# Gate, group norm and first loads of the last stage placed inside the last mixing iteration

## The chip, the cores and the metric

The kernel runs on the 8 cores of one Trainium2 chip, in one launch. Every core executes the same program on its own window of the input. Each core has a TensorE (PE, matmuls), a VectorE (DVE), a ScalarE (ACT), a GpSimd (POOL) and a SyncE (SP, which here only issues loads), and 16 DMA engines that serve the loads which SP and ACT issue. The metric is the device time of the slowest core in microseconds (us). Before the change it is 928.55 us, the median of three runs.

## The reference

One block of a streaming encoder: three sub-layers, each with a norm before and after it. Only the first touches the change.

```python
h = rms_norm(x, g_pre_mix)
proj = h @ w_in
y_a = rwkv7_time_mix(p_rwkv, ...)      # scan over the tokens, then the lines below
y_b = chunk_attention(q, k, v, rel_bias)
mixed = sigmoid(z_ga) * (y_a @ w_branch_a) + sigmoid(z_gb) * (y_b @ w_branch_b)
x = x + rms_norm(mixed @ w_out, g_post_mix)
...                                    # cross-attention, then a SwiGLU feed-forward

# the end of rwkv7_time_mix: 16 heads of 64
g = sigmoid(zg) @ gate_up
y = wkv7_scan(...)
mu = mean(y, axis=-1)
var = mean(square(y - mu), axis=-1)
y = ((y - mu) * rsqrt(var + GROUP_NORM_EPS)) * lnx_w + lnx_b
bonus = sum(r * k * bonus_scale, axis=-1) * v
out = (y + bonus) * g
```

## The kernel before

Each core owns 128 tokens and works on a window of 1024. The program has three blocks: `norm_phase`, `mix_phase`, `tail_phase`. A block ends on all engines before the next begins.

**mix_phase** goes through ten iterations (i = 0 to 9) of 18 slots. Iterations 0 to 7 project a pair of heads, 1 to 8 make the scan's chunk maps of the pair before, and 2 to 9 run the state tree of the pair before that. The order on PE is written by hand in tables (`PE_SCAN`, `PE_STATE`, `PE_LAST` and others), and DVE, ACT and POOL walk the same slots. In iteration 9, the last, PE has the tree (`h0`, `h1`, `g1` up to `h5`), whose every step waits for a short DVE operation of `state`, and sixteen units of `y_b @ w_branch_b` (`wb0` to `wb15`, two of them to a weight buffer in `b_homes`) as filler between the steps. At slot 12 come `yv` and `Y`, the scan's output for the last pair of heads (L850, L858), which ACT copies to `y_tok` (L1017). In all earlier iterations ACT has copied the other fourteen heads. `l1` and `l2`, at the end of iteration 8, make the gate's input `sgate`. SP issues all loads of this block in the order written; its last is the unit for `k_cm` (L561).

**tail_phase** starts with loads. SP issues the weight units u0, u1, ... of 512 KB into a ring of 9 (L1465): eight units `wa` (`w_branch_a`), eight `wo` (`w_out`), `cq`, `co`, then the feed-forward. ACT issues `gup` (the gate's weights, 1024 KB, L1661), the rows `ROW_LNB` and `ROW_LNW`, then, behind its first four `split`s, the own tokens `x` and three more gain rows, and two last rows (L1615). A gain row is one row of 4 KB sent to all 128 partitions, 512 KB in SBUF.

Each unit is split before use: ACT rounds it to a high part (L1624), DVE subtracts for the low part (L1732), and PE multiplies three times (L1492, L1493, L1494). ACT and DVE keep strict program order, so a split whose unit has not landed holds everything behind it. In order the stage is: DVE's group norm (`gn`, L1773 to L1789) with ACT's two small functions in it; PE's gate matmuls (L1522, L1523); POOL's bonus product and `ROW_LNB` addition (L1901, L1904); the gating (L1793); the transposes of `y` (L1514), ACT's and DVE's high and low halves; the `wa` matmuls; `merge(0)` and `merge(1)` (L1808, L1810), which mix both branches; the transposes of the merged rows; the `wo` matmuls. Ahead of `merge(0)` DVE computes `x_gained` (L1803), which waits for rows. Between the two merges it makes the low parts of u8 and u9, and behind them it has `both_gains` (L1815).

## Time and profile before

| | |
|---|---|
| three runs | 924.82, 928.55, 934.43 us; median 928.55 |
| the profiled execution | 924.38 us |
| its span, slowest core (core 6) | 922.3 us |
| spans of the eight cores | 903.3 to 922.3 us |
| busy on core 6 | PE 849.3 us (92%), DVE 529.6, ACT 436.9, POOL 214.6 |
| the chain that ended last, lines of the last stage | PE L1492, L1493, L1494 4% each; loads of gain rows 2%; loads of weight units 2% |

The span runs from the first to the last instruction of a core, and the execution's own time has about 2 us around it. Busy time is an average over stages, so the change is read in a timeline of the stretch it touches: from about 690 us, where the last iteration begins on core 6, to about 760 us, where the `wo` matmuls start.
### The profile page before, as it was taken

What the parts mean: (1) busy time and instruction counts of PE and PEld (TensorE: products, weight loads), DVE (VectorE), ACT (ScalarE), POOL (GpSimd) and SP (SyncE); (2) the same over time, 40 slices, a digit from 0 to 9 for tenths busy, and PEclk for the clock granted to TensorE, in tenths of its full rate; (3) what the DMA queues carried; (4) which work ended last, traced back from release to release, by engine and by line L of the source; (5) the groups of instructions that cost most, each with busy time, mean ns of one, the idle gap of its engine ahead of it and who ended that gap; (6) DMA issues with size and microseconds to landing.
All of it is one profiled execution on the core that took longest, in us unless ns stands there. A gap on an engine that the chain in (4) does not pass through costs nothing. (4 is left out here: it accounts for less than half of the span.)

```text
span 922.3 us, 20576 instructions; the slowest of 8 cores (903.3 to 922.3 us)
## 1 busy us (share of the span) xinstructions
PE 849.3 (92%) x8834; PEld 692.3 (75%) x8834; DVE 529.6 (57%) x1067; ACT 436.9 (47%) x673; POOL 214.6 (23%) x98
## 2 busy tenths in 40 slices
PE   2699899999999999999999999999969379899997
PEld 2578679879879878878878878856865157589986
DVE  3612584684674765467468468355011485578886
ACT  5435464454355355356355346344110234377775
POOL 0323625324414513511811811600000200100000
PEclk9899999999999999999999999999999677878888
DMA  8332222112212212212211220363460895379994
GB/s 251 82 115 84 75 72 90 53 56 82 75 55 82 77 55 81 77 55 61 91 61 50 60 72 24 111 241 121 136 213 18 263 316 211 117 242 334 317 339 164
DMA packets 37945, 117.06 MB, mean 127 GB/s; under 512 B 4032, under 2 KB 5072, under 8 KB 37728
## 3 DMA queue, kind: packets, MB, share of 16 engines
q1 hardware_dynamic: 31504, 101.07, 33.6%
q10 hardware_dynamic: 6352, 14.69, 5.0%
q8 instruction: 70, 1.15, 0.6%
q14 instruction: 19, 0.16, 0.1%
HBM read 115.17 MB, written 5.82 MB: 131 GB/s over the span
## 5 line engine op out<-in xcount | busy, mean ns | idle before, releaser
L660 PE MATMUL banks<-act_hi,w_hi 128*128 128x512 f32 (+1 forms) x528 | 201.7, 382 | 6.9 <-PEq L230 6.3
L661 PE MATMUL banks<-act_lo,w_hi 128*128 128x512 f32 (+1 forms) x528 | 187.3, 355 | 0.0
L662 PE MATMUL banks<-act_hi,w_lo 128*128 128x512 f32 (+1 forms) x528 | 186.8, 354 | 0.0
L593 POOL TENSOR_TENSOR w_lo<-w_raw,w_hi 128x1024 fp32r<-128x1024 f32 x31 | 74.3, 2398 | 256.5 <-ACT w_hi L959 256.5
L660 PEld LDWEIGHTS banks<-act_hi,w_hi 128*128 128x128 f32 x528 | 100.1, 190 | 31.8 <-issue 18.1
L1732 DVE TENSOR_TENSOR tail_w_low<-tail_w_ring,tail_w_high 128x704 fp32r<-128x704 f32 (+1 forms) x102 | 101.0, 1014 | 18.4 <-ACT tail_w_high L1624 17.9
L662 PEld LDWEIGHTS banks<-act_hi,w_lo 128*128 128x128 f32 x528 | 100.3, 190 | 12.0
L661 PEld LDWEIGHTS banks<-act_lo,w_hi 128*128 128x128 f32 x528 | 100.5, 190 | 11.0 <-issue 1.9
L1624 ACT ACTIVATE tail_w_high<-tail_w_ring 128x704 fp32r<-128x704 f32 (+1 forms) x102 | 89.5, 890 | 38.4 <-PE banks L1494 30.0
L1267 DVE TENSOR_TENSOR lane_products<-a_lanes,inverse_lanes 128x126 f32<-128x126 f32 (+22 forms) x248 | 75.7, 305 | 6.6
L1269 DVE TENSOR_TENSOR inverse_lanes<-inverse_lanes,lane_products 128x126 f32<-128x126 f32 (+22 forms) x248 | 63.7, 257 | 8.5
L1492 PE MATMUL banks<-tail_w_high,tail_act_high 128*128 128x352 f32 (+1 forms) x160 | 61.5, 384 | 2.7 <-DVE tail_act_low L1744 1.9
L1307 DVE TENSOR_TENSOR kt_tok<-kt_tok,banks 128x1024 f32<-128x1024 f32 x8 | 9.8, 1222 | 93.7 <-PE banks L679 93.7
L1493 PE MATMUL banks<-tail_w_high,tail_act_low 128*128 128x352 f32 (+1 forms) x160 | 60.2, 376 | 0.0
L1494 PE MATMUL banks<-tail_w_low,tail_act_high 128*128 128x352 f32 (+1 forms) x160 | 59.8, 373 | 0.0
L612 POOL TENSOR_TENSOR bt<-gates,mem_v 128x1024 f32<-128x1024 f32 x8 | 19.4, 2426 | 101.3 <-DVE gates L1244 101.3
L1492 PEld LDWEIGHTS banks<-tail_w_high,tail_act_high 128*128 128x128 f32 x160 | 35.7, 223 | 5.8 <-DVE tail_act_low L1744 3.0
L708 PE MATMUL banks<-h_own,w_raw 128*128 128x129 f32 (+1 forms) x288 | 36.1, 278 | 2.4 <-DVE sig_gate L1180 1.7
L1494 PEld LDWEIGHTS banks<-tail_w_low,tail_act_high 128*128 128x128 f32 x160 | 35.8, 224 | 1.7
L1493 PEld LDWEIGHTS banks<-tail_w_high,tail_act_low 128*128 128x128 f32 x160 | 35.9, 224 | 1.5
L708 PEld LDWEIGHTS banks<-h_own,w_raw 128*128 128x128 f32 x288 | 33.8, 191 | 3.3 <-DVE sig_gate L1180 2.1
L1066 ACT ACTIVATE att_v<-banks 128x320 f32<-128x320 f32 x16 | 6.1, 435 | 62.4 <-PE banks L662 62.4
(312 smaller groups left out, 1624.9 us busy)
## 6 DMA issues: line engine op xcount, KB each, us to landing
w_raw<-in_wblocks SPq DMA_DIRECT2D x59, 512.0 KB, 3.6
tail_w_ring<-in_units SPq DMA_DIRECT2D x46, 512.0 KB, 10.4
tail_w_ring<-in_ffn_units SPq DMA_DIRECT2D x64, 352.0 KB, 5.8
bias_scratch<-ext_scratch SPq DMA_DIRECT2D x8, 640.0 KB
bias<-bias_scratch ACTq DMA_DIRECT2D x8, 640.0 KB, 4.1
x_tok<-in_x_win SPq DMA_DIRECT2D x8, 512.0 KB, 12.5
w_raw<-in_mix_units SPq DMA_DIRECT2D x8, 512.0 KB, 4.5
tail_gain_rows<-in_g_rows ACTq DMA_DIRECT2D x7, 512.0 KB, 14.8
```

What stands on the lines that cost most here:

```text
L593: tt(wlo[:, n % SPLITS], loaded(pool, *SPLIT_BLOCKS[n]), whi[:, n % SPLITS].bitcast(F32), ALU.subtract).then_inc(w_lo, 1)
L660: mm(to, whi[:, s, kt], e.hi[:, kt, cols], start=kt == 0, stop=False)
L661: mm(to, whi[:, s, kt], e.lo[:, kt, cols], start=False, stop=False)
L662: last = mm(to, wlo[:, s, kt], e.hi[:, kt, cols], start=False, stop=kt == KT - 1)
L708: last = mm(banks[0][:, tokens], w[:, kt], e.h_own[:, kt, tokens], start=kt == 0, stop=kt == KT - 1)
L1267: tt(W, each(A_lane[:, s, s + 1:], pairs), row, ALU.mult).then_inc(inv, 1)
L1269: tt(T_lane[:, s + 1:, 0:pairs], T_lane[:, s + 1:, 0:pairs], W, ALU.subtract).then_inc(inv, 1)
L1492: mm(to, hi, w_high, start=kt == first, stop=False)
L1493: mm(to, lo, w_high, start=False, stop=False)
L1494: last = mm(to, hi, w_low, start=False, stop=kt == last_kt)
L1624: go(whi[:, k % SPLIT_RING, 0:width_of(u)], ring[:, u % RING, 0:width_of(u)], ACT.Copy).then_inc(w_hi, 1)
L1732: tt(wlo[:, k % SPLIT_RING, part], ring[:, u % RING, part], whi[:, k % SPLIT_RING, part].bitcast(F32), ALU.subtract).then_inc(w_lo, 1)
```

## The change

The gate, the group norm and the bonus move from `tail_phase` into iteration 9 of `mix_phase`. The group norm is cut in two: part 0 is the fourteen heads (896 columns) that iteration 8 has finished, part 1 the last two (128 columns). Buffers of the scan that iteration 8 used last take the data: `kq_tok` and `f_rows` the rows `ROW_LNB` and `ROW_LNW`, `inverse` and `b_lower` the gate's weights, `kt_tok` the own tokens `x`, `v_tok` and `h_own` two gain rows. The raw and split weight buffers of the mixing (`w_raw`, `w_hi`, `w_lo`, two slots each) become slots of the last stage's ring, so that u0 and u1 are loaded and split in iteration 9.

```diff
-PE_LAST = {n: [f"wb{n}"] for n in range(3)}
-PE_LAST.update({3 + n: [f"wb{2 * n + 3}", f"wb{2 * n + 4}"] for n in range(4)})
-PE_LAST.update({7 + n: [f"wb{11 + n}"] for n in range(5)})
+PE_LAST = {n: [f"wb{n}"] for n in range(12)}
+PE_LAST.update({13: ["wb12", "wb13"], 14: ["gate"], 15: ["wb14", "wb15"]})
+VEC_LAST = {0: ["sum", "mean", "center"], 1: ["square"], 3: ["var"], 5: ["scale"], 7: ["gain"], 9: ["add"]}
...
@@ mix_phase, SP, behind its last load
+        product_done(sp, "QE", PAIRS)
+        sp.dma_start(e.kq_tok[:], gain_row_of(e, ROW_LNB)).then_inc(e.ln_in, 16)
+        sp.dma_start(e.f_rows[:], gain_row_of(e, ROW_LNW)).then_inc(e.ln_in, 16)
+        sp.dma_start(e.inverse[:], d["gate_up2"][:, 0]).then_inc(e.gup_in, 16)
+        sp.dma_start(e.b_lower[:], d["gate_up2"][:, 1]).then_inc(e.gup_in, 16)
+        for u, name in enumerate(("l1", "l2")):
+            product_done(sp, name, PAIRS)
+            sp.dma_start(raw_slot(e, u), d["units"][u]).then_inc(e.u_in[u], 16)
+        sp.dma_start(pre_cross, gain_row_of(e, ROW_PRE_CROSS)).then_inc(e.gains_in, 16)
+        sp.wait_ge(odd_mm, PAIRS)
+        sp.dma_start(e.kt_tok[:], d["x_win"][OWN:, :]).then_inc(e.x_in, 16)
+        sp.dma_start(e.v_tok[:], gain_row_of(e, ROW_POST_MIX)).then_inc(e.gains_in, 16)
@@ mix_phase, POOL, at its end
+        for part in range(2):
+            pool.wait_ge(yv_mm, PAIRS - 1 + part)
...
+            tt(heads(own_v), heads(own_v), bonus, ALU.mult).then_inc(bonus_made, 1)
+            pool.wait_ge(e.ln_in, 32)
...
+            tt(own_v, own_v, e.kq_tok[:, of_pairs[part]], ALU.add).then_inc(bonus_made, 1)
@@ mix_phase, ACT, iteration 9
+                if i == LAST and slot == 4:
+                    group_factor(0)
                 if slot == 12 and i >= 2:
                     scan("Y", i)
+                if i == LAST and slot == 13:
+                    unit_high(0)
+                    group_factor(1)
+                    unit_high(1)
@@ mix_phase, DVE, behind the tree
+        for name in GN_STEPS[:GN_STEPS.index("var") + 1]:
+            group_norm(1, name)
+        gated(0)
+        for name in GN_STEPS[GN_STEPS.index("var") + 1:]:
+            group_norm(1, name)
+        gated(1)
+        for u in range(SPLITS):
+            unit_low(u)
@@ tail_phase, SP
-            for u in range(N_UNITS):
+            for u in range(SPLITS, N_UNITS):
@@ tail_phase, ACT
-            act.dma_start(gup[:], d["gate_up2"]).then_inc(gup_in, 16)
-            load_rows((ROW_LNB, ROW_LNW), rows_in)
...
-            act.dma_start(x[:], d["x_win"][OWN:, :]).then_inc(x_in, 16)
-            load_rows((ROW_POST_MIX, ROW_PRE_CROSS, ROW_POST_CROSS), rows_in2)
-            high_of(span(0, D), yT_mm, 0, yT_copied)
-            act.wait_ge(y_gated, 2)
-            load_rows(range(ROW_PLACES, GAIN_ROWS), rows_in3)
+            high_of(span(0, D), yT_mm, 0, yT_copied)
+            for k in range(SPLITS, SPLIT_RING):
+                split(k)
+            for n in (ROW_POST_CROSS, ROW_PRE_FFN, ROW_POST_FFN):
+                act.dma_start(rows[n], gain_row_of(e, n)).then_inc(rows_in, 16)
@@ tail_phase, DVE
-            tt(x_gained[:], x[:], gain_row(ROW_PRE_CROSS), ALU.mult).then_inc(gains_own, 1)
...
             merge(0)
             used("wa", (4, 5))
             merge(1)
-            tt(both_gains[:], gain_row(ROW_POST_MIX), gain_row(ROW_PRE_CROSS), ALU.mult).then_inc(gains_own, 1)
             low_of(span(0, D), mT_copied, 0, mT_lo)
             used("wa", (6, 7))
             used("wo", range(4))
+            vec.wait_ge(e.gains_in, 32)
+            tt(both_gains[:], rows[ROW_POST_MIX], rows[ROW_PRE_CROSS], ALU.mult).then_inc(gains_own, 1)
+            vec.wait_ge(e.x_in, 16)
+            tt(x_gained[:], x[:], rows[ROW_PRE_CROSS], ALU.mult).then_inc(gains_own, 1)
```

How the order of instructions moves, at three places. First PE, from the late steps of the tree (`chunk_add,chunk_map` and `state,chunk_map`) to the transposes of `y_tok` in the last stage. The rows with `att_out` are the `wb` units, one instruction to a unit; `v_own,own_v_rows` and `state,own_state_rows` are `yv` and `Y`. Before:

```order
L695 MATMUL banks<-v_cm,att_out 128x512 x2
L680 MATMUL banks<-chunk_add,chunk_map 64x64 x2
L695 MATMUL banks<-bias,att_out 128x512 x2
L680 MATMUL banks<-state,chunk_map 64x64 x2
L695 MATMUL banks<-k_cm,att_out 128x512 x2
L850 MATMUL banks<-v_own,own_v_rows 64x64 x4
L858 MATMUL banks<-state,own_state_rows 64x64 x4
L208 UNCONDITIONAL_BRANCH
L1475 UNCONDITIONAL_BRANCH
L1522 MATMUL banks<-tail_ffn_hidden,sig_gate 128x512
```

And now:

```order
L741 MATMUL banks<-state,chunk_map 64x64 x2
L763 MATMUL banks<-v_cm,att_out 128x512 x2
L918 MATMUL banks<-v_own,own_v_rows 64x64 x4
L926 MATMUL banks<-state,own_state_rows 64x64 x4
L763 MATMUL banks<-bias,att_out 128x512 x2
L756 MATMUL banks<-inverse,sig_gate 128x512
L757 MATMUL banks<-b_lower,sig_gate 128x512
L756 MATMUL banks<-inverse,sig_gate 128x512
L757 MATMUL banks<-b_lower,sig_gate 128x512
L763 MATMUL banks<-k_cm,att_out 128x512 x2
L215 UNCONDITIONAL_BRANCH
```

Four `wb` units have moved from before `Y` to behind it, and the four gate matmuls stand between them, ahead of the block's end. Second DVE in the last iteration, now, from the tree's first operations to its last and on to the block's end:

```order
L1361 TENSOR_TENSOR probs<-y_tok 128x896
L1278 TENSOR_TENSOR chunk_add<-banks,chunk_decay 128x3x64
...
L1292 TENSOR_SCALAR state<-banks,chunk_decay 128x64
L1372 TENSOR_TENSOR y_tok<-y_tok,v_own 128x896
L1294 SCALAR_TENSOR_TENSOR state<-banks,chunk_decay,chunk_add 128x64
...
L1380 TENSOR_TENSOR y_tok<-banks,y_tok 128x512
L1380 TENSOR_TENSOR y_tok<-banks,y_tok 128x384
...
L1380 TENSOR_TENSOR y_tok<-banks,y_tok 128x128
L1385 TENSOR_TENSOR w_lo<-w_raw,w_hi 128x1024 x2
```

Before, these tree operations stood alone, and nothing followed the last of them (L1205) in the block; now a wide operation stands ahead of each step's, and part 1, the gating and two low parts follow. Third SP, now, from its last load for the mixing to the first ones of the last stage:

```order
L601 DMA k_cm<-in_mix_units 128x1024
L624 DMA kq_tok<-in_g_rows 128x1024
L625 DMA f_rows<-in_g_rows 128x1024
L626 DMA inverse<-in_gate_up 128x1024
L627 DMA b_lower<-in_gate_up 128x1024
L630 DMA w_raw<-in_units 128x1024 x2
L631 DMA h_own<-in_g_rows 128x1024
L633 DMA kt_tok<-in_x_win 128x1024
L634 DMA v_tok<-in_g_rows 128x1024
L215 UNCONDITIONAL_BRANCH
L1592 UNCONDITIONAL_BRANCH
L1605 DMA tail_w_ring<-in_units 128x1024 x7
```

Nine loads of 512 KB are issued ahead of the block's end that stood behind it, the gate's weights as two.

## Rows read from the trace of the kernel before

**Rows 1.** Spans and mean granted clock of two cores of one die
```profile
core 4: 914.4 us, clock 0.967
core 6: 922.3 us, clock 0.942
```

**Rows 2.** Timeline of PE on core 6, end of mixing to the wo matmuls
```profile
712.76 1.98 PE L695 MATMUL banks<-k_cm,att_out 128*128 128x512 f32 x4
714.67 0.45 PE L850 MATMUL banks<-v_own,own_v_rows 64*64 64x64 f32 x8
715.19 0.34 PE L858 MATMUL banks<-state,own_state_rows 64*64 64x64 f32 x8
724.56 2.08 PE L1522 MATMUL banks<-tail_ffn_hidden,sig_gate 128*128 128x512 f32 x2 [9.02 <-DMA tail_ffn_hidden<-in_gate_up]
...
737.41 1.97 PE L1514 MATMUL banks<-consts,y_tok 128*128 128x128 f32 x8 [4.78 <-DVE y_tok L1793]
739.94 0.80 PE L1492 MATMUL banks<-tail_w_high,tail_act_high 128*128 128x512 f32 x1 [0.56 <-DVE tail_act_low L1744]
...
760.42 0.80 PE L1492 MATMUL banks<-tail_w_high,tail_act_high 128*128 128x512 f32 x1 [0.62 <-DVE tail_act_low L1744]
```

**Rows 3.** Timeline of DVE on core 6, 695 to 759 us
```profile
695.80 0.35 DVE L1180 SCALAR_TENSOR_TENSOR sig_gate<-banks,par,sig_gate 128x128 f32<-128x128 f32 x1 [2.54 <-ACT sig_gate L1137]
...
700.32 0.28 DVE L1192 TENSOR_TENSOR chunk_map<-banks,chunk_decay 128x128 f32<-128x128 f32 x1
...
716.61 1.22 DVE L1773 TENSOR_REDUCE tail_group_stats<-y_tok 128x16 f32<-128x1024 f32 x1 [0.29 <-issue]
717.86 0.25 DVE L1775 TENSOR_SCALAR tail_group_stats<-tail_group_stats 128x16 f32<-128x16 f32 x1
...
731.87 1.23 DVE L1786 TENSOR_TENSOR y_tok<-y_tok,tail_gain_rows 128x1024 f32<-128x1024 f32 x1 [8.09 <-DMA tail_gain_rows<-in_g_rows]
...
736.67 1.29 DVE L1793 TENSOR_TENSOR y_tok<-banks,y_tok 128x512 f32<-128x512 f32 x2
...
752.48 1.23 DVE L1803 TENSOR_TENSOR tail_x_gained<-tail_x_own,tail_gain_rows 128x1024 f32<-128x1024 f32 x1 [2.60 <-DMA tail_gain_rows<-in_g_rows]
...
754.95 2.35 DVE L1732 TENSOR_TENSOR tail_w_low<-tail_w_ring,tail_w_high 128x1024 fp32r<-128x1024 f32 x2
...
757.94 0.69 DVE L1810 TENSOR_TENSOR tail_merged<-tail_merged,gates 128x512 f32<-128x512 f32 x1
```

**Rows 4.** Timeline of ACT on core 6; ACTq is its loads being issued
```profile
715.61 0.28 ACT L1017 ACTIVATE y_tok<-banks 128x128 f32<-128x128 f32 x1 [19.11 <-PE banks L858]
...
723.92 1.06 ACT L1624 ACTIVATE tail_w_high<-tail_w_ring 128x1024 fp32r<-128x1024 f32 x1 [1.39 <-DMA tail_w_ring<-in_units]
...
733.32 1.06 ACT L1624 ACTIVATE tail_w_high<-tail_w_ring 128x1024 fp32r<-128x1024 f32 x1 [1.21 <-DMA tail_w_ring<-in_units]
...
750.64 1.06 ACT L1624 ACTIVATE tail_w_high<-tail_w_ring 128x1024 fp32r<-128x1024 f32 x1 [0.72 <-DMA tail_w_ring<-in_units]
```

**Rows 5.** Timeline of POOL on core 6, all of it between 690 and 762 us
```profile
716.18 1.90 POOL L1901 TENSOR_TENSOR tail_merged<-v_own,bonus 128x1024 f32<-128x1024 f32 x1 [120.55 <-POOLq L208]
731.92 3.39 POOL L1904 TENSOR_TENSOR tail_merged<-tail_merged,tail_gain_rows 128x1024 f32<-128x1024 f32 x1 [13.84 <-DMA tail_gain_rows<-in_g_rows]
```

**Rows 6.** Windows of core 6: busy us and counts, PEclk, DMA share, GB/s
```profile
740.00:753.00 13.00, 13.00 (x48) 10.56 (x48) 10.35 (x11) 6.39 (x7) 0.00 (x0) 0.81 0.95 322
840.00:860.00 20.00, 20.00 (x114) 19.95 (x113) 17.72 (x23) 15.49 (x22) 0.00 (x0) 0.81 1.01 341
```

**Rows 7.** Timeline of SP's queue on core 6: its last load of the mixing
```profile
689.76 0.33 SPq L561 DMA_DIRECT2D k_cm<-in_mix_units  x1
```

**Rows 8.** The page's loads by line: count, size, median us to landing
```profile
w_raw<-in_wblocks SPq DMA_DIRECT2D x59, 512.0 KB, 3.6
```

**Rows 9.** The page's costliest groups: POOL's subtraction, busy us and mean ns
```profile
L593 POOL TENSOR_TENSOR w_lo<-w_raw,w_hi 128x1024 fp32r<-128x1024 f32 x31 | 74.3, 2398 | 256.5 <-ACT w_hi L959 256.5
```

**Rows 10.** Timeline of PE on core 4: its first wo matmul
```profile
762.47 0.79 PE L1492 MATMUL banks<-tail_w_high,tail_act_high 128*128 128x512 f32 x1 [0.62 <-DVE tail_act_low L1744]
```

**Rows 11.** Windows of core 4, columns as in rows 6
```profile
840.00:880.00 40.00, 36.97 (x218) 34.03 (x216) 33.67 (x43) 31.61 (x44) 0.00 (x0) 1.00 1.00 332
```

More of the change, by code:

```diff
@@ L690, in step @@
                 last.then_inc(done if part == PARTS[product] - 1 else g_used, 1)
+            elif name == "gate":
+                pe.wait_ge(e.gup_in, 32)
+                pe.wait_ge(sg_made, 2)
+                for h in range(2):
+                    mm(banks[h], e.sgate[:, 0], e.inverse[:, hs[h]], start=True, stop=False)
+                    last = mm(banks[h], e.sgate[0:32, 1], e.b_lower[0:32, hs[h]], start=False, stop=True)
+                last.then_inc(done, 1)
             elif product == "wb":
@@ L1484, in unit @@
                     for n, kt in enumerate(kts):
[L1485 removed]
+                        last = mm(to, lhs(kt), raw_slot(e, u)[:, n * width:(n + 1) * width], start=kt == first, stop=kt == last_kt)
                 else:
@@ L1518, in _ @@
             place = lambda kt: (ahi[:, kt], alo[:, kt])
-            pe.wait_ge(gup_in, 16)
-            for h in range(2):
-                mm(e.ps[h], e.sgate[:, 0], gup[:, 0, half(h)], start=True, stop=False)
-                last = mm(e.ps[h], e.sgate[0:32, 1], gup[0:32, 1, half(h)], start=False, stop=True)
-            last.then_inc(gate_mm, 1)
-            transposed(e.y_tok, y_gated, 0, yT_mm)
+            transposed(e.y_tok, None, 0, yT_mm)
             gemm("wa", 2, place, KT, yT_lo)
@@ L1611, in _ @@
             go = nc.scalar.activation
-            def load_rows(rows, done):
-                for n in rows:
-                    act.dma_start(rowg[:, n % ROW_PLACES], bass.AP(tensor=d["g_rows"].tensor, offset=n * D, ap=[[0, P], [1, D]])).then_inc(done, 16)
             def split(k):
@@ L1758, in gained_half @@
             def gained_half(bank, row, h):
-                tt(mixed[:, half(h)], span(bank + h, HALF), gain_row(row)[:, half(h)], ALU.mult).then_inc(gained_u, 1)
+                tt(mixed[:, half(h)], span(bank + h, HALF), rows[row][:, half(h)], ALU.mult).then_inc(gained_u, 1)
             def residual(n):
```

194 lines of the change are left out of this document (117 added, 77 removed).

## The prediction

> **What bounds the kernel now.** I read the cores first. Core 6 sets the time; core 4 of the same die is 7.9 us shorter at a higher mean clock [rows 1]. Then I followed PE on core 6. It works without a gap up to `yv` and `Y`, which end at 715.5, stands 9.02 us until the gate's weights have landed, does the gate, and starts the transposes of `y` at 737.41, the `wa` matmuls at 739.94 and the `wo` matmuls at 760.42 [rows 2]. So between Y and `wo` lie 44.9 us, with 13 us of `wa` in them [rows 6]. DVE shows what is waited for: its first norm operation starts at 716.61, then it stands 8.09 us for the row `ROW_LNW`, and at 752.48, with `wa` nearly over, it waits again for rows, ahead of both merges [rows 3]. ACT waits for weight units: u0 starts at 723.92, u3 at 733.32, u9 at 750.64, each released by its load [rows 4]. The DMA engines were busy 95% of 740 to 753 at 322 GB/s [rows 6]. The stretch is bound by loads that can only start when the mixing block ends, and the chain norm, bonus, gate stands behind them.
>
> **The change part by part.** All times are on core 6's clock.
>
> *Y comes earlier.* Four `wb` units go behind Y. Two units are 1.98 us [rows 2], about 1.9 at their pace, so Y ends 3.8 us earlier, at 711.7, if the tree keeps up. DVE's queue now has a wide norm operation ahead of each tree operation. A 1024-wide one is 1.22 to 1.23 us [rows 3], so one of 896 columns about 1.07. The first four (1.07 + 0.25 + 1.07 + 1.07) can start when `sgate` is done at 696.15 and end at 699.7; the tree's first operations end now at 700.60 [rows 3], and 0.5 us later then. After that PE has two `wb` units (1.9 us) between steps and DVE one wide and one to three short operations, at most 1.07 + 0.7. I cost this at nothing; cover is almost used up, and each place where it is not enough delays PE, with Y behind it.
>
> *The loads in the last iteration.* SP's last mixing load goes out at 689.76 [rows 7]; nine of 512 KB (0.524 MB) follow by 699. Alone one lands in 3.6 us [rows 8], and at 322 GB/s each further one takes 1.63 us. Of the first five (`k_cm` and four) the last lands at 689.8 + 3.6 + 6.5 = 699.9. The rows are wanted at about 705, the gate's weights at 713.6. Even at half the rate the last of them lands at 706.4. Hidden. `k_cm`, first of the ten, is wanted only behind Y.
>
> *POOL.* The bonus product and the addition, 1.90 and 3.39 us for 1024 columns [rows 5], become 1.7 and 3.0; part 0 ends at about 699.9 + 3.0 = 702.9, and DVE wants it at 707.5. Part 1 is an eighth of that, behind `yv`. Hidden by 4 us.
>
> *From Y to the block's end.* ACT copies Y (0.28 us [rows 4]); DVE's five small operations (0.25 each [rows 3]) end near 713.8. PE: two `wb` units to 713.6, the gate to 717.4, two units to 719.3. The gate is four matmuls, eight records like four units: 3.8 us at the clock it has there, where it took 8 us cold (2.08 for two records [rows 2]). DVE waits for the gate: 717.4 + 1.15 for 896 gated columns (1.29 for 1024) + 4 x 0.3 + 2.35 for the low parts of u0 and u1 [rows 3] = 722.2. The next block starts 0.3 us after the last instruction (715.89 to 716.18 [rows 4, 5]): 722.5, where it was 716.2. That is 6.3 us later, with norm, gate and two splits done.
>
> *To `wa`.* The transposes start at once, and from there to the first `wa` matmul it is 2.5 us as now (737.41 to 739.94 [rows 2]): 725.0, **14.9 us earlier**.
>
> *From `wa` to `wo`.* Not all of that is kept. `merge(1)` on DVE and the high parts of the merged rows on ACT stand behind the splits of u8 and u9, in program order. u2 to u9 are issued from 722.5, and the three rows on ACT's queue go out when u3 has landed. Loads on the two queues are served together: from 716.2 to 733.3 ACT's two rows and 1 MB of weights landed beside u0 to u3, 2.1 MB each [rows 3, 4]. So u9 waits for its own eight and all three rows: 722.5 + 3.6 + 10 x 1.63 = 742.4. Then ACT 1.06 (743.5), DVE 1.2 for the low part (744.7), the two operations of `merge(1)` at 0.69 each (746.1) and 1.1 for the transposes under which DVE's low part lies: `wo` at 747.2 for 760.42. `both_gains`, 1.2 us of DVE between `merge(1)` and the low part, and the wait for rows at 752.48 are gone from this path. Both go behind the `wo` splits, where PE is busy for 14 us. **Sum: 13.2 us earlier.** `wa` itself would be over at 738.1.
>
> *Behind that* all is as before: the same units in the same order, PE or loads as bound. At worst the loads bind to the end. Then it counts that their stream starts 6.3 us later and carries nine loads less (14.7 us): 8.4 us gained. That is the lower bound of a gain with no new wait.
>
> So the profiled execution, 924.4 us, goes to 911.2. The median of three, 928.55, is 4.2 above it; I give the forecast on its scale: **915.4 us**.
>
> **The rivals.**
>
> *A. The three rows don't hold up u9* (their loads come behind units issued before them). u9 then lands at 722.5 + 3.6 + 7 x 1.63 = 737.5, and `wo` starts at 742.3: 18.1 us gained, 910.4 us. Against it stand the loads of two queues landing side by side [rows 3, 4]. 14%.
>
> *B. Loads bind to the end.* 8.4 us gained, 920.1. For it: core 4 had its loads busy at 1.00 and PE only 36.97 of 40 us in the feed-forward [rows 11]. Against: core 6, which sets the time, had PE busy 20.00 of 20 [rows 6]. 15%.
>
> *C. The tree is held up.* If cover fails at four of DVE's wide operations, Y comes 4 x 1.1 = 4.4 us later: 8.8 us gained, 919.7. POOL's addition now runs beside DVE's two-input operations in the tree. It took 3.39 us where POOL's subtraction of the same size takes 2.40 [rows 5, 9], while DVE's operation beside it kept its 1.23 [rows 3]; so POOL pays, 1 us, and it has 4. 8%. The Trainium skill (GPSIMD Engine Reference, the row on SBUF interfaces in its table) has POOL share them with VectorE, with contention when VectorE reads two SBUF inputs. By that rule DVE could pay too, and C would be the likelier; the trace agrees only as to POOL.
>
> *D. The clock takes it back, and more.* In the feed-forward core 6 had a granted clock of 0.81 and core 4 of 1.00 [rows 6, 11], and from its first `wo` matmul to its end core 6 takes 161.9 us and core 4 151.9 [rows 1, 2, 10]. Dense matmuls that reach 0.81 earlier than now take 0.235 us more per us. A change that takes waits of PE away could bring that level on earlier. It has to come 56 us earlier to eat the 13.2 us, and 95 us earlier, inside the mixing, to make the kernel 1% slower, 938 us. Nothing in the mixing changes before 696, so this would need other cores' work to count. 6%, of that 3% slower by over 1%. The Trainium skill (TensorE: Matmul & The Clock Gate, Part 1) has a whole die held at 13/16 while several of its cores run dense matmuls; by that rule D would be likelier, and the trace, with 0.81 and 1.00 on one die, agrees only with the level.
>
> *E. It does not do what it says:* a load or wait in the last iteration holds the block's end back until what was a wait behind it is one before it, about nothing gained, 928. It takes loads 13 us late, and by the sum above they have 4 to 13 us to spare. 5%.
>
> **How the numbers follow.** The forecast, A excluded, with 10.5 to 16 us gained, has 52%: 912.5 to 918. A has 14, B 15, C 8, D 6, E 5. The bounds of the sum are 8.4 and 18.1 us, and the median of three itself lies up to 4 us from the runs' ends, so the range is 907 to 922 us; it leaves out D, E and the tails of A and B. About 1% (9.3 us) is what a measurement of this kernel can tell from no change. Faster by over 1% are the forecast, A and half of B and C with what lies near them, less some spread: 79%. Within 1% are the rest of B and C, E and half of D: 18%. Slower: 3%.
>
> **What would show it.** In the profile after: Y's matmuls end 3.8 us nearer to the tree's first step; the gate's records are about 0.5 us apart, not 1.0; the first transposes of `y_tok` come 11 us after Y; `wa` starts 2.5 us behind them; ACT waits for the loads of u2 to u9 and `merge(1)` comes right behind the low part of u9, with PE idle 5 us or more ahead of it. If PE goes from `wa` to `wo` in 3 us, A holds. If DVE's tree operations start late against PE's, it is C; if POOL's addition waits for rows beyond 705, E. Wrong would be the sum if the block's end came later than 724, or if the splits behind it cost PE a wait within `wa`, which I take to be at most what u9 costs anyway.

## The result and the profile after

Over twenty executions of each on one chip the kernel before had a median of 930.55 us and the changed kernel 923.98 us. The ratio is 0.9935, with a 95% interval of 0.9913 to 0.9957: 6 us faster, where 13.2 us, a ratio of 0.986, had been forecast, and the time lies above the range of 907 to 922 us. Some executions of most kernels run at a lower clock and take several per cent longer; the medians here and below count them, while the ratios and the counts of core spans leave them out, so the two can differ a little. The profiled execution of the changed kernel took 927.7 us, more than the one before it (924.38). Three later comparisons, each on a chip of its own, gave 0.9889, 0.9916 and 0.9901, so the gain is 6 to 10 us.

Spans and mean granted clock of two cores of the changed kernel; the slowest is now core 4 [rows 1]:

```profile
core 4: 925.8 us, clock 0.947
core 6: 909.1 us, clock 0.953
```

Core 6 against core 6 is 13.2 us shorter, which is the number of the sum; why that says little is told further down. PE on core 6 of the changed kernel, in the columns of [rows 2]:

```profile
711.10 0.34 PE L926 MATMUL banks<-state,own_state_rows 64*64 64x64 f32 x8
...
713.19 1.02 PE L756 MATMUL banks<-inverse,sig_gate 128*128 128x512 f32 x2
...
716.25 1.12 PE L757 MATMUL banks<-b_lower,sig_gate 32*128 32x512 f32 x2
717.30 1.98 PE L763 MATMUL banks<-k_cm,att_out 128*128 128x512 f32 x4
722.41 1.94 PE L1654 MATMUL banks<-consts,y_tok 128*128 128x128 f32 x8 [3.12 <-PEq L215]
724.91 0.79 PE L1632 MATMUL banks<-w_hi,tail_act_high 128*128 128x512 f32 x1 [0.56 <-DVE tail_act_low L1863]
...
741.18 0.60 PE L1654 MATMUL banks<-consts,tail_merged 128*128 128x128 f32 x4
747.14 1.11 PE L1654 MATMUL banks<-consts,tail_merged 128*128 128x128 f32 x4 [5.36 <-DVE tail_merged L1901]
747.91 0.78 PE L1632 MATMUL banks<-w_hi,tail_act_high 128*128 128x512 f32 x1
```

Y starts at 711.10 for 715.19, the gate takes 4.1 us, the transposes of `y_tok` start at 722.41 for 737.41, `wa` at 724.91 for 739.94 and `wo` at 747.91 for 760.42. DVE on the same core:

```profile
706.80 1.08 DVE L1372 TENSOR_TENSOR y_tok<-y_tok,v_own 128x896 f32<-128x896 f32 x1
708.78 0.28 DVE L1294 SCALAR_TENSOR_TENSOR state<-banks,chunk_decay,chunk_add 128x64 f32<-128x64 f32 x1 [0.89 <-PE banks L741]
...
717.41 1.16 DVE L1380 TENSOR_TENSOR y_tok<-banks,y_tok 128x512 f32<-128x512 f32 x2 [4.13 <-PE banks L757]
...
744.53 1.23 DVE L1851 TENSOR_TENSOR w_lo<-w_raw,w_hi 128x1024 fp32r<-128x1024 f32 x1 [1.84 <-ACT w_hi L1753]
745.67 0.68 DVE L1899 TENSOR_TENSOR tail_merged<-banks,gates 128x512 f32<-128x512 f32 x1
746.39 0.69 DVE L1901 TENSOR_TENSOR tail_merged<-tail_merged,gates 128x512 f32<-128x512 f32 x1
```

The waits of [rows 3], 8.09 us for a row and 2.60 us for another ahead of the merges, are gone. DVE's wide norm operations lie in the tree, and it still waits for PE there (0.89 us ahead of the second row), while PE stands idle for less than 0.1 us in all between the first steps of the tree and Y, so the tree isn't held up. The last two splits before `merge(1)`, u8 and u9, wait for their loads, on ACT:

```profile
740.38 1.06 ACT L1753 ACTIVATE w_hi<-tail_w_ring 128x1024 fp32r<-128x1024 f32 x1 [2.01 <-DMA tail_w_ring<-in_units]
743.44 1.06 ACT L1753 ACTIVATE w_hi<-w_raw 128x1024 fp32r<-128x1024 f32 x1 [2.01 <-DMA w_raw<-in_units]
```

Two windows of core 6 (columns as in [rows 6]), and two of core 4:

```profile
735.00:748.00 13.00, 5.07 (x23) 3.48 (x22) 8.09 (x9) 3.68 (x5) 0.00 (x0) 0.93 0.99 307
840.00:860.00 20.00, 20.00 (x115) 19.92 (x114) 17.38 (x23) 15.45 (x23) 0.00 (x0) 0.81 0.98 319
```

```profile
660.00:680.00 20.00, 19.93 (x208) 16.49 (x207) 0.69 (x1) 1.81 (x5) 1.69 (x1) 0.81 0.29 95
840.00:860.00 20.00, 19.16 (x121) 18.45 (x120) 16.96 (x22) 15.61 (x22) 0.00 (x0) 1.00 1.01 326
```

In the last 13 us before `wo` core 6 has PE busy for 5.07 us and the DMA engines for 0.99 of the time. Core 4 ran at 0.81 inside the mixing, at 660 us, where core 4 of before had 1.00. Its PE shows what came of it: the tree's second step, then the transposes of the merged rows:

```profile
708.99 1.17 PE L741 MATMUL banks<-chunk_add,chunk_map 64*64 64x64 f32 x28 [0.15 <-PE banks L857]
...
759.28 0.70 PE L1654 MATMUL banks<-consts,tail_merged 128*128 128x128 f32 x4
766.37 1.12 PE L1654 MATMUL banks<-consts,tail_merged 128*128 128x128 f32 x4 [6.39 <-DVE tail_merged L1901]
```

In the profiled execution before, the same step of the tree (its first matmuls on `chunk_add`, "the tree" from here on) started between 690.4 and 699.8 us on the eight cores; now between 694.8 and 709.0. So one core met the sum and the slowest did not. Three theories came of it, which the expectations below name by their letters. **K:** the clock gives the gain back, 0.81 on more cores. **L:** loads between `wa` and the end give it back. **M**, formed after k4: the mixing ahead of the last iteration has become slower, by the new places of its tiles in SBUF.

### The profile page after: what moved, and what is told of

Its sections match the earlier page's. It is cut to its first block and busy times, and to the rows that moved or that the text cites. A ratio compares the mean times of both kernels' runs of the same rounds, so it can differ in the third digit from the quotient of the medians.

```text
span 925.8 us, 20596 instructions; the slowest of 8 cores (903.2 to 925.8 us)
## 1 busy us (share of the span) xinstructions
PE 856.4 (93%) x8834; PEld 690.2 (75%) x8834; DVE 529.3 (57%) x1076; ACT 437.5 (47%) x675; POOL 212.6 (23%) x100
## 5 line engine op out<-in xcount | busy, mean ns | idle before, releaser
L1851 DVE TENSOR_TENSOR tail_w_low<-tail_w_ring,tail_w_high 128x704 fp32r<-128x704 f32 (+1 forms) x40 | 39.8, 1006 | 11.8 <-ACT tail_w_high L1753 11.3
L1851 DVE TENSOR_TENSOR w_lo<-tail_w_ring,w_hi 128x704 fp32r<-128x704 f32 (+1 forms) x38 | 37.6, 1010 | 12.4 <-ACT w_hi L1753 11.9
L1753 ACT ACTIVATE tail_w_high<-tail_w_ring 128x704 fp32r<-128x704 f32 (+1 forms) x40 | 35.2, 884 | 14.8 <-DMA tail_w_ring<-in_units 7.9
L776 PE MATMUL banks<-h_own,w_raw 128*128 128x129 f32 (+1 forms) x288 | 39.2, 292 | 2.6 <-DVE sig_gate L1269 1.7
L1753 ACT ACTIVATE w_hi<-tail_w_ring 128x704 fp32r<-128x704 f32 (+1 forms) x38 | 33.5, 888 | 15.3 <-DMA tail_w_ring<-in_units 10.4
L776 PEld LDWEIGHTS banks<-h_own,w_raw 128*128 128x128 f32 x288 | 36.7, 204 | 3.8 <-DVE sig_gate L1269 2.2
L1632 PE MATMUL banks<-w_hi,tail_act_high 128*128 128x352 f32 (+1 forms) x80 | 31.8, 397 | 7.5 <-DVE w_lo L1851 5.7
L1027 ACT ACTIVATE w_hi<-w_raw 128x1024 fp32r<-128x1024 f32 x31 | 32.8, 1058 | 2.2 <-DMA w_raw<-in_wblocks 2.2
L1046 ACT ACTIVATE probs<-probs,att_less_max 128x640 f32<-128x640 f32 x16 | 13.1, 821 | 41.6 <-DVEq L1308 41.6
L1632 PE MATMUL banks<-tail_w_high,tail_act_high 128*128 128x352 f32 (+1 forms) x80 | 28.2, 352 | 1.5 <-DVE tail_w_low L1851 1.5
## 6 DMA issues: line engine op xcount, KB each, us to landing
tail_w_ring<-in_units SPq DMA_DIRECT2D x34, 512.0 KB, 10.8
w_raw<-in_units SPq DMA_DIRECT2D x12, 512.0 KB, 10.6
```

Source lines behind the costliest of these rows:

```text
L776: last = mm(banks[0][:, tokens], w[:, kt], e.h_own[:, kt, tokens], start=kt == 0, stop=kt == KT - 1)
L1027: go(whi[:, n % SPLITS], loaded(act, *SPLIT_BLOCKS[n]), ACT.Copy).then_inc(w_hi, 1)
L1632: mm(to, hi, w_high, start=kt == first, stop=False)
L1753: go(high_slot(e, k)[:, 0:width_of(u)], raw_slot(e, u)[:, 0:width_of(u)], ACT.Copy).then_inc(w_hi, 1)
L1851: tt(low_slot(e, k)[:, part], raw_slot(e, u)[:, part], high_slot(e, k)[:, part].bitcast(F32), ALU.subtract).then_inc(w_lo, 1)
```

## The experiments

All times are medians beside the kernel before on the same chip. From each profile I also counted PE's matmul records: the time from the first to the 6901st (all of the mixing up to about 590 us, in which no instruction is changed), mean over the eight cores, and the time from the tree's start to the first `wo` matmul, mean over the cores that had no 0.81 before `wo`. "Core spans" are the spans of the single cores in all executions of a comparison.

| kernel | us | before | ratio, 95% | 6900 matmuls | tree to `wo` |
|---|---|---|---|---|---|
| before, profiled | | | | 574.0 | 61.4 |
| changed, k1 | 916.18 | 925.34 | 0.9889 (0.9833 to 0.9945) | 576.4 | 51.3 |
| changed, k15 | 912.99 | 920.48 | 0.9916 (0.9891 to 0.9941) | 576.3 | 51.9 |
| changed, k18 | 915.86 | 925.26 | 0.9901 (0.9866 to 0.9936) | 575.7 | 51.2 |
| k2, rows late | 914.13 | 925.34 | 0.9872 (0.9816 to 0.9929) | 575.7 | 45.7 |
| k3, zero activations in before | 928.66 | 925.34 | 1.0003 (0.9966 to 1.0039) | 574.0 | 62.0 |
| k4, zero activations in changed | 921.66 | 925.34 | 0.9983 (0.9954 to 1.0012) | 576.9 | 52.0 |
| k5, places in before | 924.98 | 924.11 | 1.005 (1.0005 to 1.0095) | 576.0 | 61.4 |
| k6, wider `eps` | 919.56 | 924.11 | 0.991 (0.9856 to 0.9963) | 576.1 | 51.6 |
| k7, `wb` before Y | 916.69 | 924.11 | 0.9962 (0.9926 to 0.9999) | 575.6 | 52.8 |
| k8, wider `eps`, rows late | 913.96 | 924.11 | 0.9891 (0.9843 to 0.9939) | 577.2 | 46.0 |
| k9, weights first, in before | 925.69 | 926.28 | one execution | 577.1 | 61.7 |
| k10, six tiles first, in before | 925.43 | 926.28 | one execution | 573.8 | 61.6 |
| k11, widest `eps` | 917.93 | 926.28 | 0.9901 (0.9863 to 0.9939) | 576.5 | 50.8 |
| k12, widest `eps`, rows late | 913.72 | 926.28 | 0.9843 (0.9801 to 0.9886) | 577.1 | 45.7 |
| k13, weights at the end | 912.81 | 920.48 | 0.9913 (0.9884 to 0.9942) | 576.1 | 50.9 |
| k14, weights at the end, rows late | 910.05 | 920.48 | 0.9882 (0.9857 to 0.9907) | 576.8 | 46.1 |
| k16, places kept | 908.09 | 925.26 | 0.9849 (0.9812 to 0.9886) | 573.9 | 51.4 |
| k17, kept and rows late | 908.67 | 925.26 | 0.9855 (0.981 to 0.9901) | 574.4 | 46.5 |

**The changed kernel again (k1).**

> The changed kernel again, in five rounds beside the kernel before. Theory K (clock): the change is worth some 10 to 13 us on a core at an equal granted clock, and the rest is taken by a granted clock of 0.81 on more cores or for longer; cores of the two kernels with the same mean clock then differ by 10 to 13 us in span, and the mean clock over all cores is lower in the changed kernel. Theory L (loads): the gain is given back to loads between `wa` and the end; cores with the same mean clock then differ by 6 us or less, and the mean clocks are alike. Both expect 922 to 926 us for about 930.

9 us faster. Cores with a mean clock of 0.965 or more took 902.7 us for 909.1 of before, and those below 0.96 took 913.4 for 919.7: 6.4 and 6.3 us. By the expectation that is L's figure. But K expected a lower clock in the changed kernel, and here it was higher (0.81 on 2 of 8 cores in the profile; 6 of 40 core spans with a mean clock below 0.96, for 54 of 136 of before). And the mean clock is a poor yardstick here, as the change itself takes out time at 0.50. Core spans below 0.96 are 10.6 us longer than the others, so an execution that has one is slowed by it: the slowest core was one of them in 16 of 17 executions of before and in 2 of 5 of the changed kernel.

**The three rows late (k2).**

```diff
             for k in range(SPLITS, SPLIT_RING):
                 split(k)
-            for n in (ROW_POST_CROSS, ROW_PRE_FFN, ROW_POST_FFN):
-                act.dma_start(rows[n], gain_row_of(e, n)).then_inc(rows_in, 16)
...
+            for n in (ROW_POST_CROSS, ROW_PRE_FFN, ROW_POST_FFN):
+                act.dma_start(rows[n], gain_row_of(e, n)).then_inc(rows_in, 16)
```

> The changed kernel with ACT's three gain rows issued behind the copy of the first half of `cT` and no longer behind the split of u3. Only their place in time is changed. L expects u9 to land up to 5 us earlier, the gap of PE ahead of the transposes of the merged rows to go, `wo` to start up to 5 us earlier and the time to fall by 3 to 5 us, to about 920. K expects the same earlier `wo`, but the tail behind it longer by most of that, since its start stands at 0.81 anyway on the slowest cores: 922 to 924. If the rows are served behind the weights already (rival A), nothing moves: 924.

The transposes of the merged rows, by PE of core 1, first in k1, then in k2. The wait ahead of the second four falls from 6.01 to 1.52 us on this core, and from 5.7 to 2.5 us on the mean:

```profile
735.42 0.60 PE L1654 MATMUL banks<-consts,tail_merged 128*128 128x128 f32 x4
742.03 1.11 PE L1654 MATMUL banks<-consts,tail_merged 128*128 128x128 f32 x4 [6.01 <-DVE tail_merged L1901]
```

```profile
735.50 0.60 PE L1654 MATMUL banks<-consts,tail_merged 128*128 128x128 f32 x4
737.61 0.66 PE L1654 MATMUL banks<-consts,tail_merged 128*128 128x128 f32 x4 [1.52 <-DVE tail_merged L1901]
```

So the rows did hold u9 up, and rival A is out for the changed kernel. Of the 5.6 us in front of `wo` 1.9 come back behind it (155.1 us from `wo` to the end, for 153.2 in k1, on cores with no 0.81), in the cross attention and ahead of the feed-forward. The mean core is 3.1 us shorter (901.2 for 904.3); in the median it is 2 us, inside the interval. The four later pairs that differ in the rows alone (k6 and k8, k11 and k12, k13 and k14, k16 and k17) agree: 4.8 to 5.6 us from the tree to `wo`.

**Zero activations in both kernels (k3, k4).**

```diff
-                nc.vector.tensor_scalar(xb[:, i], xb[:, i], st[:, 0, i:i + 1], None, ALU.mult).then_inc(x_normed, 1)
+                nc.vector.tensor_scalar(xb[:, i], xb[:, i], st[:, 0, i:i + 1], 0.0, ALU.mult, ALU.mult).then_inc(x_normed, 1)
...
-                    go(wide(ahi)[:, half(h)], src[:, half(h)], ACT.Copy).then_inc(done, 1)
+                    go(wide(ahi)[:, half(h)], src[:, half(h)], ACT.Copy, scale=0.0).then_inc(done, 1)
```

(and the low parts of the last stage multiplied by these zeros)

> The kernel before with its activations multiplied by zero where they are normed and where the last stage splits them, so that nearly every matmul multiplies zeros; the instructions and their sizes are the same. Under K, if the granted clock depends on what the matmuls multiply, it is 1.00 on all cores and the time falls to what a core at 1.00 takes: 910 to 915 us. If the clock depends only on how many matmuls run, nothing changes: 930 us, with cores at 0.81 in the last stage.

> The changed kernel with the same zero activations as the run before it. If those keep the clock at 1.00, K expects the full gain between these two: 10 to 13 us (898 to 903 us); L expects 6 us or less, since loads don't depend on the data. If the clock is as with real data, about 924 us and nothing is told apart.

928.66 us before and 921.66 changed, beside 925.34: 7 us, but their ratios to the kernel before (1.0003 and 0.9983) differ by 0.2% only, so the size of the gain is not settled by this pair. The granted clock did not go to 1.00: six of the eight cores of k3 had 0.81 for a time, so 0.81 does not need real activations. Two windows of k3, cores 0 and 6:

```profile
660.00:680.00 20.00, 17.38 (x183) 14.50 (x181) 0.00 (x0) 3.83 (x8) 0.00 (x0) 0.81 0.45 150
```

```profile
840.00:860.00 20.00, 20.00 (x115) 19.92 (x114) 17.37 (x23) 15.41 (x23) 0.00 (x0) 0.81 1.01 325
```

These profiles also show that the tree comes later, and M came of that: on cores with no 0.81 up to there it started at 695.6 us on the mean in the kernel before and at 695.7 in k3, but at 699.3 in the changed kernel's first profile, 698.7 in k1 and 698.3 in k4.

**The new places in the kernel before (k5).**

```diff
+            e.w_raw = e.sb("w_raw", [P, RAWS, KT, P], ctx=mix)
+            e.w_hi, e.w_lo = (e.sb(n, [P, SPLITS, KT, P], F32R, mix) for n in ("w_hi", "w_lo"))
+            e.inverse, e.b_lower, e.f_rows, e.kt_tok, e.kq_tok, e.v_tok = (e.sb(n, [P, D], ctx=mix) for n in ("inverse", "b_lower", "f_rows", "kt_tok", "kq_tok", "v_tok"))
+            e.eps_place = e.sb("eps_place", [P, 2], ctx=mix)
             e.par = e.sb("par", [P, Q_N], ctx=mix)
             e.hi = e.sb("act_hi", [P, KT, SEQ], F32R, mix)
             e.lo = e.sb("act_lo", [P, KT, SEQ], F32R, mix)
-            e.w_raw = e.sb("w_raw", [P, RAWS, KT, P], ctx=mix)
-            e.w_hi, e.w_lo = (e.sb(n, [P, SPLITS, KT, P], F32R, mix) for n in ("w_hi", "w_lo"))
```

(`eps_place` stands for the place of `eps`. The six tiles are also taken out of the mixing's own list, which changes no instruction.)

> The kernel before, its instructions and their order unchanged, with the tiles of the mixing at the places in SBUF that the changed kernel gives them (`w_raw`, `w_hi`, `w_lo`, the six token-major tiles and 8 bytes for `eps` ahead of `par`, `act_hi` and `act_lo`). In the changed kernel the tree of the last iteration starts some 3 us later than in the kernel before on cores at a clock of 1.00 (698.5 for 695.7), and matmuls between 45 and 66 us are 0.233 us apart for 0.227, though no instruction there is changed. Theory M (places in memory): this kernel shows both, and is 3 us slower than the kernel before. If the cause is another (order of instructions, semaphores, the cores' common loads), it is like the kernel before: 0 us, matmuls 0.227 us apart.

Three matmuls in a row on core 1, in the kernel before and in k5. They start 0.22 or 0.23 us apart in the one and 0.23 or 0.24 in the other, on the same operands and with no wait:

```profile
50.17 0.39 PE L660 MATMUL banks<-act_hi,w_hi 128*128 128x512 f32 x1
50.39 0.39 PE L661 MATMUL banks<-act_lo,w_hi 128*128 128x512 f32 x1
50.62 0.39 PE L662 MATMUL banks<-act_hi,w_lo 128*128 128x512 f32 x1
```

```profile
50.20 0.39 PE L662 MATMUL banks<-act_hi,w_hi 128*128 128x512 f32 x1
50.44 0.39 PE L663 MATMUL banks<-act_lo,w_hi 128*128 128x512 f32 x1
50.67 0.39 PE L664 MATMUL banks<-act_hi,w_lo 128*128 128x512 f32 x1
```

574.0 became 576.0 us, and the kernel 0.5% slower (0.05 to 0.95%). M holds: the same instructions in the same order lose 2 us by the places of their tiles alone. The expected 3 us are not all there: the tree started at 696.9 us for 695.9, and cores at 0.965 and more took 912.2 us for 909.6.

**Width of `eps` (k6, k8, k11, k12).**

```diff
-        e.eps = e.sb("eps", [P, 2])
+        e.eps = e.sb("eps", [P, 16])
```

> The changed kernel with `eps` 64 bytes wide and no longer 8, so that `par`, `act_hi`, `act_lo` and all tiles behind them lie 56 bytes further. Under M, if what counts is how the tiles stand to 64 bytes, as they did in the kernel before, the matmuls at 45 to 66 us are 0.227 us apart again, the tree starts about 3 us earlier and the kernel gains 3 us: about 911 to 921 where the changed one takes 914 to 924. If only distances between tiles count, or M is wrong: no change.

> The changed kernel with the three rows issued late (as in the run with late rows) and `eps` 64 bytes wide. If the two effects are apart from each other they add: wa to wo 18 us for 23.6, and the tree 3 us earlier if M holds by 64 bytes; 5 to 7 us less than the changed kernel on the mean core. If M does not hold, as the run with late rows: 3 us less on the mean core.

> The changed kernel with `eps` 1716 bytes wide, so that `w_hi` and `act_hi` lie a multiple of 2048 bytes apart; it was a multiple of 4096 in the kernel before and is 340 bytes off one in the changed kernel. If PE's weight loads and its moving reads collide by their distance, the matmuls at 45 to 66 us are 0.227 us apart again (45.1 us from the 23rd to the 194th), the tree starts 2 to 3 us earlier, and the kernel gains as much. If not, 46.1 us and no change.

> The changed kernel with both: tiles a multiple of 2048 bytes apart, and the three rows issued late. With late rows alone the mean core was 901.2 us for 904.3 and the median 914.1 for 916.2. If the distance counts, another 2 to 3 us less: about 911. If not, as with late rows alone.

(k11 and k12 have 429 for 16; k8 and k12 also have the late rows.) 576.1, 577.2, 576.5 and 577.1 us for the 6900 matmuls: neither of these distances, by 64 or by 2048 bytes, gives the speed back. The times go with the rest: 919.56 and 917.93 without late rows (before 924.11, 926.28), 913.96 and 913.72 with them.

**The `wb` units before Y (k7).**

```diff
-PE_LAST = {n: [f"wb{n}"] for n in range(12)}
-PE_LAST.update({13: ["wb12", "wb13"], 14: ["gate"], 15: ["wb14", "wb15"]})
+PE_LAST = {n: [f"wb{n}"] for n in range(3)}
+PE_LAST.update({3 + n: [f"wb{2 * n + 3}", f"wb{2 * n + 4}"] for n in range(4)})
+PE_LAST.update({7 + n: [f"wb{11 + n}"] for n in range(5)})
+PE_LAST.update({14: ["gate"]})
```

> The changed kernel with the sixteen `wb` units at the slots that they had in the kernel before, all ahead of Y; only the gate stays behind Y. My step on Y: Y ends 3.4 to 3.8 us later; the two `wb` units between Y and the gate are gone, so the gate ends 1.9 us later, and the two behind the gate were hidden, so the first transposes and `wo` come 1.5 to 2 us later: 1.5 to 2 us slower than the changed kernel. If loads of u2 to u9 set when `wo` starts, the same, since they too start when the block ends. If the gain were in moving Y alone, 3.8 us slower.

PE of core 1 in k7, Y and the first transposes, and then the same in k1:

```profile
712.80 0.34 PE L928 MATMUL banks<-state,own_state_rows 64*64 64x64 f32 x8
...
722.39 1.94 PE L1656 MATMUL banks<-consts,y_tok 128*128 128x128 f32 x8 [5.03 <-PEq L217]
```

```profile
708.66 0.34 PE L926 MATMUL banks<-state,own_state_rows 64*64 64x64 f32 x8
...
719.96 1.94 PE L1654 MATMUL banks<-consts,y_tok 128*128 128x128 f32 x8 [3.12 <-PEq L215]
```

From the tree to Y it is 17.0 us for 13.6, from Y to the transposes 9.6 for 11.3: of the 3.4 us by which Y moved, 1.7 reach the transposes. So moving Y works as the prediction said, and is worth half of what Y moves.

**Which tiles (k9, k10).** k9 is k5 with only the first two added lines, k10 k5 with only the third and fourth.

> The kernel before with only `w_raw`, `w_hi` and `w_lo` moved ahead of `par`, `act_hi` and `act_lo`; the six token-major tiles stay where they were. What is read is PE alone: the time from its 23rd to its 194th matmul (45.1 us in the kernel before, 46.1 with all places of the changed kernel) and from its first to the 6901st (574.0 and 576.0). If the order of the weights and the activations in memory, or the 332 bytes of `par` now between them, makes PE's reads collide: 46.1 and about 576. If the six tiles do it: 45.1 and 574.

> The kernel before with the six token-major tiles and 8 bytes moved ahead of `par`, and the weights behind `act_lo` as before. The counterpart of the run with the weights first: 45.1 us from the 23rd to the 194th matmul if the weights' place counts, 46.1 if the six tiles' place does; the rest of the 2 us (574.0 to 576.0 for 6900 matmuls) goes with one or the other.

577.1 us with the weights ahead of the activations, 573.8 with the six tiles there. So it is the places of `par`, the activations and the weights against each other, and not the six tiles. The stretch from the 23rd to the 194th matmul, by which the expectations meant to tell them apart, took 45.5 us in both, since it holds waits of other lengths too. The steps alone, from one start to the next where they are 0.20 to 0.26 us, do tell: in this stretch their mean over the eight cores is 0.227 us in before, k3, k10, k16 and k17, and 0.232 to 0.234 us in all fifteen other profiles, the first changed one and k9 among them.

**The weights elsewhere in the changed kernel (k13, k14).**

```diff
...
-        e.w_raw = e.sb("w_raw", [P, RAWS, KT, P])
-        e.w_hi, e.w_lo = (e.sb(n, [P, SPLITS, KT, P], F32R) for n in ("w_hi", "w_lo"))
+        e.w_lo, e.w_hi = (e.sb(n, [P, SPLITS, KT, P], F32R, side="right") for n in ("w_lo", "w_hi"))
+        e.w_raw = e.sb("w_raw", [P, RAWS, KT, P], side="right")
```

> The changed kernel with `w_raw`, `w_hi` and `w_lo` at the upper end of SBUF, behind the activations, where they still outlive the mixing; the six token-major tiles stay ahead of `par`. If it is the weights lying ahead of the activations that costs, the first 6901 matmuls take 574 us again and not 576.5, the tree starts 2.5 us earlier, and the kernel gains 2 to 3 us on the mean core. If it is the exact distance of before (72 KB) that counts, 576 to 577 and no change.

> The same places, and the three gain rows issued late. The two gains should add: 574 us for the first 6901 matmuls, 18 us from wa to wo, 5 to 6 us less than the changed kernel on the mean core, near 911 us. If the places don't help, as late rows alone, 3 us less.

> The changed kernel on the same chip, to compare with: 576.5 us for the first 6901 matmuls, 23 to 24 us from wa to wo, 6 to 10 us less than the kernel before.

(`side="right"` takes the places from the upper end of SBUF; k14 also has the late rows.) 576.1 and 576.8 us: behind the activations is not enough, and k13's ratio is that of k15 (0.9913 and 0.9916). k15 is worth more than the control that it was meant to be. On this chip not one of the 88 core spans of before and 48 of the changed kernel shows a mean clock below 0.96, and no core of k15's profile has 0.81 at any time. Two cores of k15, its slowest and its fastest:

```profile
core 1: 909.2 us, clock 0.975
core 2: 899.7 us, clock 0.981
```

With cores like these the change still brings 7.5 us and not 13, so K is out as the reason here. It is not out for all of the spread between the chips. In the twenty executions of the result 76 of the changed kernel's 112 core spans were below 0.96, and the slowest core in each counted execution was one of them; it gained 6 us. Where such cores were rarer in the changed kernel (6 of 40 in k1, 15 of 56 in k18) it gained 9 to 10. How much the clock took on the result's own chip stays open, as the core spans of before are on record there for the profiled execution only.

**The old places in the changed kernel (k16, k17, k18).**

```diff
...
+        e.par = at("par", [P, Q_N], F32, front)
+        e.hi, e.lo = e.at("act_hi", [P, KT, SEQ], 0, F32R), e.at("act_lo", [P, KT, SEQ], KT, F32R)
         e.w_raw = e.sb("w_raw", [P, RAWS, KT, P])
...
-        e.ring = sb("w_ring", [P, RING - RAWS, 2 * HALF])
+        e.ring = e.at("tail_w_ring", [P, RING - RAWS, 2 * HALF], 0)
...
-        hT = sb("cross_in_T", [P, KT, P])
+        hT = e.at("tail_cross_in_T", [P, KT, P], 7)
...
-        qT, oT = sb("cross_q_T", [P, MH, P]), sb("cross_out", [P, MH, P])
-        pr, pT = sb("cross_probs", [P, MH, MEM]), sb("cross_probs_T", [P, MH, 2 * P])
+        qT, oT = e.yb[:, 0:MH], e.yb[:, MH:2 * MH]
+        pr, pT = (t[:].rearrange("p (h n) -> p h n", h=MH) for t in (e.v_own, e.kq_tok))
```

(`e.at` puts a tile at a multiple of 4 KB behind the start of `act_hi`, so that the last stage can use the activations' space again, with the weights behind it where they were before. k17 also has the late rows.)

> The changed kernel with `par`, `act_hi`, `act_lo`, `w_raw`, `w_hi` and `w_lo` at the very places that they had in the kernel before, and the six token-major tiles behind them. The last stage keeps its rings and row buffers inside the area of `act_hi` and `act_lo`, and its attention tiles in `att_out`, `v_own` and `kq_tok`, which are free by then. If the places of these six tiles against each other are the cause: 574 us for the first 6901 matmuls instead of 576.5, the tree at 696, 2 to 3 us less than the changed kernel. If 576 or more again, the cause lies in other tiles and stays open.

> The same and the three rows issued late. If both hold they add: mean core 5 to 6 us below the changed kernel, ratio to the kernel before about 0.985 or lower. If the places don't, as late rows alone, 3 us less on the mean core.

> The changed kernel on the same chip as these two, to compare with: 576.5 us for the first 6901 matmuls, 23 to 24 us from wa to wo.

573.9 and 574.4 us for the 6900 matmuls, and 575.7 in k18: the mixing is as fast as before. The three matmuls of core 1 again, in k16, 0.23 and 0.22 us apart:

```profile
49.89 0.39 PE L726 MATMUL banks<-act_hi,w_hi 128*128 128x512 f32 x1
50.12 0.39 PE L727 MATMUL banks<-act_lo,w_hi 128*128 128x512 f32 x1
50.34 0.39 PE L728 MATMUL banks<-act_hi,w_lo 128*128 128x512 f32 x1
```

The tree starts at 694.9 us on the mean core of k16 and at 697.0 in k17, for 695.9 of before and 698.2 of the changed kernel; single profiles scatter by about a us. The slowest and the fastest core of k16:

```profile
core 7: 904.4 us, clock 0.979
core 3: 892.5 us, clock 0.984
```

908.09 us is 7.8 below k18 and 17.2 below the kernel before, ratio 0.9849. Part of that is the clock: 2 of 40 core spans lie below 0.96, for 15 of 56 in k18; at 0.965 and more the mean core takes 899.6 for 902.6, the 3 us that the tree shows. k17 shortens that mean to 897.0, but not the median. Both beat both kernels. The ratios do not rank them beyond that: k12, with slow places and late rows on another chip, has 0.9843.

## Why the prediction was wrong

The last stage moved as described, but the sum put at nothing a cost that is there, and mis-sized others. The mean over the 26 cores of the changed kernel that had no 0.81 up to there (k1, k15, k18 and the first profile), against the kernel before:

| step | forecast | measured |
|---|---|---|
| mixing up to the tree | 0 | 2.3 us lost (698.2 for 695.9) |
| tree to the transposes | 14.9 gained | 13.4 gained (24.9 for 38.3) |
| transposes to `wa` | 2.5, as before | 2.0 to 2.5 |
| `wa` to `wo` | 1.7 lost (22.2 for 20.5) | 3.5 lost (24.1 for 20.6) |
| tree to `wo` in all | 13.2 gained | 10.1 gained (51.3 for 61.4) |
| behind `wo` | 0 | 0.4 lost (153.8 for 153.4, cores with no 0.81) |

10.1 - 2.3 - 0.4 is 7.4 us, and the chip without 0.81 measured 7.5. The 5.8 us missing from 13.2 are 2.3 in the mixing, 3.1 from the tree to `wo` and 0.4 behind it, and that last is within the spread of the cores (151.9 to 154.6 us in before). The 2.3 has a spread of about 1 us too; the 6900 matmuls, which scatter less, say the same (576.3 for 574.0). L is right in part: from `wa` to `wo` 1.8 us more are lost than forecast.

*The step that failed* is "Nothing in the mixing changes before 696". It was read from the order of the instructions, which is the same; but the change puts the weights' tiles ahead of the activations so that they outlive the mixing. k5 and k9 show that the places alone cost 2.0 and 3.1 us over the 6900 matmuls, and k16 that keeping them gives it back. The allocations were part of the change, and the prediction gave them no price and no rival.

*Loads of u2 to u9.* The wait is where it was forecast: PE stands 5.36 us ahead of the second transposes, and k2 shows the rows' share. Its size was wrong: I put the loads at the 322 GB/s of [rows 6], and core 6 moved 307 from 735 to 748. u9's split began at 743.44, 1 us late; on core 4 it began 22.9 us behind the first `wa` matmul (762.67 for 739.77), on core 6 18.5. From `wa` to `wo` the cores took 19.6 to 27.4 us.

*Y, gate and block's end.* Y moved 3.4 us for 3.8, and from its end to the transposes it is 11.0 us for 10.8. The rest of the 1.5 us missing up to the transposes is the choice of core 6, whose way from Y to the transposes was 22.2 us in the kernel before, where the mean over the cores was 21.3.

*One core for eight.* Core 6 against core 6 gives 13.2 us, but not by the steps of the sum: from the tree to `wo` it gained 11.9, behind `wo` 0.6, and its tree started 0.7 us earlier (697.5 for 698.2), where that of the mean core came later. Between two executions a core's tree varies by some 4 us either way, so the match was luck.

*The rivals.* A: shown wrong by k2. B: not seen; from `wo` on the cores without 0.81 take what they took. C: not seen; the tree took 13.6 us with its matmuls back to back, and DVE waited for PE in it. E: not seen; the transposes came 11.3 us behind the start of Y on all 26 cores. D came closest: the profiled execution had 0.81 on all eight cores at some time, before had it on two. Four of the eight had it from 646 to 651 us on, inside the mixing, as D had said it could come, and their spans are 919.1 us on the mean, for 911.3 of the four that had it from 763 on. It was over at 805 to 813 us there and did not last to the end, as D's price had assumed. But k15 shows the gain fall short by as much without any 0.81. So D explains the slow profile and not the missing 5.8 us, and its share in the result's own 6 us is open. Whether the change brings the early 0.81 is open as well: eight of the 112 cores profiled with the changed order of instructions and real activations had it, none of the 32 with the old order, and four of the eight of k3, which has the old order and zero activations. What sets how often 0.81 comes is open.

What stays open, too, is how places act on PE: which of the three pairs of tiles it is, and by which distance. k13 has the weights behind the activations and is slow; k10 and k16 have them 72 KB behind `act_hi` and are fast; no other distance was found that is.

## What to carry to other kernels

A change that moves tiles in SBUF touches every stage that uses them: compare the time between the same two matmuls in a stage whose instructions are unchanged, over all cores, before you put a gain or loss down to the stage that was edited. A sum on one core's timeline is a forecast for that core; make it on the mean of all eight, and look at how much the load-bound stretch varies among them. When later loads share the DMA engines with the ones that are waited for, issue them behind the wait: here that took 5.6 us out of the way from the tree to `wo`, of which 1.9 came back.
